# Hybrid trunk block on eight cores: y products a tile later, 12 light chunks a group, load limit on the last 15 chunks

## The edit

In each group the y products of the group before are put one tall tile later (not for the last group); the first norm of y and its transpose move two steps and one step back. The split of a group's third tall chunk goes behind the convolution of the first and the extra steps there. A group takes 12 light chunks, so 8 fewer are left behind the last group (2 instead of 10). The limit on loads in flight holds for loads that begin in the last 15 chunks, and no longer from the first chunk of the SwiGLU block.

```diff
--- before.py
+++ after.py
@@ -76,6 +76,7 @@
 RING = 10 * CHUNK
 LOAD = 2 * CHUNK
 LANDINGS = 12
+TAIL = 15
 IN_FLIGHT = 2 * LOAD
 TURNS = 3
 
@@ -84,7 +85,7 @@
 DT_HALF = (KT // 2 + 1) * SSD_HEADS
 REACH = CONV_TAPS - 1
 FIRST_LIGHTS = 6
-LIGHTS_PER_GROUP = 11
+LIGHTS_PER_GROUP = 12
 
 
 W_Q, W_Z0, W_Z1, W_GA, W_GB, W_PB, W_PA, W_O, W_GU, W_DOWN = 0, 1, 2, 3, 4, 5, 6, 7, 8, 14
@@ -158,9 +159,9 @@
         extra[g, 3].append(("scores_cb", (g,), 1))
         for f in range(4):
             extra[(g, f + 3) if f < 3 else (g + 1, 0)].append(("x_turn", (g, f), 1))
-        extra[g + 1, 1].append(("y", (g,), 0))
-    extra[4, 1].append(("y_norm", (0,), 0))
-    extra[4, 4].append(("y_turn", (0,), 1))
+        extra[g + 1, 2 if g < SSD_GROUPS - 1 else 1].append(("y", (g,), 0))
+    extra[4, 3].append(("y_norm", (0,), 0))
+    extra[4, 5].append(("y_turn", (0,), 1))
     extra[SSD_GROUPS, 1].append(("y_norm", (1,), 0))
     extra[SSD_GROUPS, 2].append(("y_turn", (1,), 1))
     extra[2, 0].append(("q_turn", (), 1))
@@ -175,11 +176,13 @@
             add("tall", g, f, chunk=True)
 
             following = {0: (g, 2), 1: None, FEATS - 1: (g + 1, 0)}.get(f, (g, f + 1))
-            if following and following[0] < SSD_GROUPS:
+            if f and following and following[0] < SSD_GROUPS:
                 add("tall_split", *following)
             add("convolve", g, f)
             for kind, details, turns in extra[g, f]:
                 add(kind, *details, turns=turns)
+            if f == 0:
+                add("tall_split", *following)
             upto = LIGHTS_PER_GROUP * (f + 1) // FEATS
             lights(upto - LIGHTS_PER_GROUP * f // FEATS)
 
@@ -438,12 +441,11 @@
         def _(sp_eng):
             sp_eng.dma_start(rows[0:QUADS], a["rows"]).then_inc(rows_landed, 16)
             sp_eng.dma_start(pack[:], a["pack"]).then_inc(consts_landed, 16)
-            limited = chunk_of["wide", W_GU, 0]
             params = places[chunk_of["wide", W_PA, 0]][0]
             for n, (first, end, at, width, free, begin) in enumerate(loads):
                 if free:
                     sp_eng.wait_ge(chunk_used, free)
-                if first >= limited:
+                if first >= len(places) - TAIL:
                     wait_landed(sp_eng, max(m for m in range(n - 1) if sum(loads[i][3] for i in range(m, n + 1)) > IN_FLIGHT))
                 src = a["weights"][begin:begin + P * width].rearrange("(p c) -> p c", p=P)
                 sp_eng.dma_start(ring[:, at:at + width], src).then_inc(load_landed[n % LANDINGS], 16)
```

## The program it belongs to

```python
def token_mixer(x, ...):
    z, xbc, dt, q, k, v, ga, gb = split(x @ w_in)
    xbc = silu(causal_depthwise_conv(xbc, conv_w, conv_b))      # 4 taps
    xs, bm, cm = split(xbc)                                     # 4096, 8*128, 8*128
    dt = softplus(dt + dt_bias)
    y = ssd_chunked(xs, dt, -exp(a_log), bm, cm) + d_skip * xs  # 8 groups of 8 heads of 64
    y = y * silu(z)
    y_ssd = rms_norm_by_group(y) * ssd_norm_w
    y_att = sliding_window_sink_attention(q, k, v, sinks)
    return (sigmoid(ga) * (y_ssd @ w_pa) + sigmoid(gb) * (y_att @ w_pb)) @ w_o

x = layer_norm(ALPHA * x + token_mixer(x), ln1_g, ln1_b)
x = layer_norm(ALPHA * x + (silu(x @ w_gate) * (x @ w_up)) @ w_down, ln2_g, ln2_b)
```

## Where the time went without the edit

| what | value |
|---|---|
| time, median of 3 runs | 1067.71 us (1062.13 to 1068.65) |
| the profiled execution's own time | 1069.74 us |
| span of the profiled core (slowest) | 1068.0 us; the eight cores 1060.8 to 1068.0 us |
| moved by DMA | 352.60 MB, mean 330 GB/s |
| busy share of the span | PE 70%, DVE 26%, ACT 19% |
| chain that ended last | DMA 64%, PE 25%, DVE 5%, ACT 3% |

### Its profile

One profiled execution on the slowest core, in us unless ns is written; L12 is line 12 of the kernel. 1 busy time (PEld: TensorE's weight loads), 2 busy tenths in 40 slices (PEclk: granted clock), 3 DMA queues, 4 the chain that ended last, 5 costly groups with the idle time before them and its releaser, 6 DMA issues.

```text
span 1068.0 us, 10440 instructions; the slowest of 8 cores (1060.8 to 1068.0 us)
## 1 busy us (share of the span) xinstructions
PE 743.2 (70%) x4453; PEld 378.8 (35%) x4453; DVE 281.7 (26%) x484; ACT 205.0 (19%) x301; POOL 2.3 (0%) x11
## 2 busy tenths in 40 slices
PE   1688699969997999699955665555654554555545
PEld 0345466747775676477510211000100111110001
DVE  1242655556655645374500001000000000000001
ACT  2141443335442534243300100000000000000000
POOL 0000000000000000000000000000000000000000
PEclk9799799989998999799975686656556667566566
DMA  9999999999999999999999999999999999999996
GB/s 274 334 335 339 337 331 334 336 314 322 339 335 339 332 335 339 327 314 336 339 336 334 337 322 330 339 340 336 343 338 332 339 330 332 340 336 344 329 338 242
DMA packets 25549, 352.60 MB, mean 330 GB/s; under 512 B 2840, under 2 KB 3100, under 8 KB 3484
## 3 DMA queue, kind: packets, MB, share of 16 engines
q1 hardware_dynamic: 25504, 351.94, 98.0%
HBM read 351.67 MB, written 0.26 MB: 330 GB/s over the span
## 4 chain that ended last, share of the span: by engine, by line
DMA 64%; PE 25%; DVE 5%; ACT 3%; issue 2%; SPq 0%; DVEq 0%; ACTq 0%
DMA ring_sb<-weights 64%; PE tall_ps L559 9%; PE wide_ps L540 6%; PE tall_ps L561 4%; PE y_ps L668 2%; ACT w_hi_sb L744 2%; DVE conv_sb L917 2%; DVE w_lo_sb L1022 2%; PE turn_ps L596 1%; PE turn_ps L491 1%; PE y_ps L559 1%; DVE conv_sb L910 1%; DVE proj_sb L904 0%; PE wide_ps L526 0%; ACT L782 0%
## 5 line engine op out<-in xcount | busy, mean ns | idle before, releaser
L559 PE MATMUL tall_ps<-x_hl_sb,w_hi_sb 128*128 128x512 f32 x640 | 233.6, 407 | 9.9 <-DVE proj_sb L904 7.3
L540 PE MATMUL wide_ps<-ring_sb,x_t_sb 128*32 128x512 f32 (+1 forms) x768 | 143.0, 886 | 122.5 <-DMA ring_sb<-weights 121.8
L561 PE MATMUL tall_ps<-x_hl_sb,w_lo_sb 128*128 128x256 f32 x640 | 180.6, 282 | 0.0
L1022 DVE TENSOR_TENSOR w_lo_sb<-ring_sb,w_hi_sb 128x1024 fp32r<-128x1024 f32 (+1 forms) x98 | 117.1, 1214 | 211.0 <-ACT w_hi_sb L744 210.7
L559 PEld LDWEIGHTS tall_ps<-x_hl_sb,w_hi_sb 128*128 128x128 f32 x640 | 121.4, 190 | 72.5 <-issue 34.5
L744 ACT ACTIVATE w_hi_sb<-ring_sb 128x1024 fp32r<-128x1024 f32 (+1 forms) x98 | 100.6, 1045 | 151.7 <-DMA ring_sb<-weights 77.5
L561 PEld LDWEIGHTS tall_ps<-x_hl_sb,w_lo_sb 128*128 128x128 f32 x640 | 122.0, 191 | 0.0
L540 PE MATMUL wide_ps<-ring_sb,hidden_t_sb 128*32 128x512 f32 (+1 forms) x360 | 70.8, 927 | 57.1 <-DMA ring_sb<-weights 57.1
L540 PEld LDWEIGHTS wide_ps<-ring_sb,x_t_sb 128*32 128x32 f32 x768 | 26.2, 143 | 235.6 <-DMA ring_sb<-weights 189.1
L540 PE MATMUL wide_ps<-ring_sb,pack_sb 128*32 128x512 f32 x640 | 85.8, 647 | 20.6 <-DMA ring_sb<-weights 20.6
L1096 DVE TENSOR_TENSOR hidden_sb<-gate_h_sb,wide_ps 128x512 f32<-128x512 f32 (+1 forms) x3 | 1.9, 643 | 269.1 <-PE wide_ps L540 269.1
(11 more groups left out here) (166 smaller groups left out, 447.6 us busy)
## 6 DMA issues: line engine op xcount, KB each, us to landing
ring_sb<-weights SPq DMA_DIRECT2D x151, 2048.0 KB, 14.7
ring_sb<-weights SPq DMA_DIRECT2D x15, 1536.0 KB, 9.5
ring_sb<-weights SPq DMA_DIRECT2D x2, 1792.0 KB, 10.9
x_raw_sb<-x_win SPq DMA_DIRECT2D x1, 2048.0 KB, 19.1
ring_sb<-weights SPq DMA_DIRECT2D x2, 1024.0 KB, 10.1
ring_sb<-weights SPq DMA_DIRECT2D x1, 1600.0 KB, 35.1
ring_sb<-weights SPq DMA_DIRECT2D x2, 512.0 KB, 6.7
pack_sb<-pack SPq DMA_DIRECT2D x1, 801.0 KB, 7.1
```

The source lines that it names most:

```text
L540: mm = pe.matmul(wide(w)[OWN * j:OWN * j + OWN, first:first + n], stationary(w, k), weights[:, n * j:n * j + n], start=k == 0 and not resi ...
L559: pe.matmul(bank, hi[:, cols], x.rearrange("p o t -> p (o t)"), start=m == 0 and k == 0, stop=False, skip_group_check=True)
L561: mm = pe.matmul(bank[:, 0:SEQ], lo[:, cols], x[:, 0, :], start=False, stop=m == 1 and k == KT // 2 - 1, skip_group_check=True)
L1022: V.tensor_tensor(w_lo[:, m, 0:n], weights[:, cols], w_hi[:, m, 0:n].bitcast(F32), ALU.subtract).then_inc(lo_done, 1)
```

## Forecast, written ahead of the run

The weight stream was taken as the bound; 6.0 us from the groups plus 1.9 us from the limit made 7.9 us at best, about 6.5 counted, giving 1061 us, 8 times in 10 between 1052 and 1069.

## On the chip

The kernel now needs 1.2% less time.

The changed kernel took 1053.14 us (1051.71 to 1054.21) where the kernel before took 1066.83 us (1062.13 to 1068.65); the ratio is 0.9876, with an interval of 0.985 to 0.9903. That is 13.7 us, 1.2% faster, inside the range of the forecast and over twice the 6.5 us that it counted on. A ratio here leaves out the executions in which the cores of a die were slowed at a lower clock, so it can differ from the quotient of the two medians by some 0.15%.

What follows compares the result with a forecast made beforehand.

Steps and rivals of the forecast that it cites:

- The weight stream is the bound: Where the change acts: 352 MB a core with DMA engines nearly always busy; the end comes when the last bytes have arrived.
- Three slow stretches of the groups, brought to 338 GB/s, give 6.0 us: Groups, 180:240, 240:300 and 420:480 us: from 329, 330 and 321 GB/s to 338, giving 1.6 + 1.4 + 3.0 us.
- TensorE's wait for the copy of the transposed x (x_tm), before the y products, is slack: Groups, before the y products: 29.4 us of waiting, nearly all hidden behind DMA, so slack for the ring, not saved time.
- Twelve light chunks give 3.1 us of cover a group: Each group: 18 MB instead of 17, so the stream has 3.1 us more to cover the same heavy work.
- Lifting the limit is worth 1.9 us: Over some 430 us formerly under the load limit: a gain of 1.5 GB/s on 338, worth 1.9 us.
- A deep queue may let the DMA engines drift apart: Long stage behind the mixer: 338 to about 331 GB/s, 9 us lost, about 1076 us; slower by over 1%: 0.07.

## Looking back

### Why the prediction came out on the right side and too small

The measured gain was 13.7 us, 1066.83 to 1053.14, where about 6.5 were forecast. The main cause is that the weight stream ran faster in the two long stages, 341.4 GB/s in the groups and 342.5 in the SwiGLU block instead of 333.3 and 336.6, with some 3.6 to 4.4 loads under way instead of 2.0 to 2.5. At these rates 11.4 us were won in the groups, 0.2 behind them and 5.2 in the SwiGLU block, and 2.7 lost near the end: 14.1 us beside the 13.7 measured.

That loads in flight raise the rate was tested in a later comparison, in which the changed kernel won 6.6 us (1050.12 beside 1056.71 us). Given a limit of two loads everywhere, with all work and its order the same, it took 1055.54 us: 5.4 us were given back on the slowest core, and about half of 4.5 us in the mean of the cores; the rest is that the cores ended further apart. The rate fell by 3.0 GB/s in the groups and 1.7 in the SwiGLU block. The other traces point the same way. In the SwiGLU block, where the kernels differ in the limit only, two loads ran at 336.6 to 342.3 GB/s in seven traces and the deep queue at 342.5 to 345.4 in four, and the deep queue was ahead by 1.1 to 5.9 in each of four comparisons. In the groups the old order (loads landing in 14.4 to 16.6 us) ran at 333.3 to 340.9 GB/s in five traces, the new one without a limit there (20.3 to 22.6 us) at 341.4 to 343.3 in five. What is not shown is that loads in flight account for all of the 13.7 us: that comparison's rates rose by 8.1 and 5.9 GB/s, roughly three times what the test took away, and no test was made in it.

- **The weight stream is the bound, and where the DMA engines' share is 1.00 it runs at its best, 338 GB/s.** The first half is right: bytes did not change, and the end moved with the rate. The second half is not. The kernel before shows 1.00 at 333 GB/s, the changed kernel 1.00 at 343 (core 4 of each; us, busy times, clock, DMA share, GB/s):

```profile
120.00:180.00 60.00, 55.22 (x361) 38.61 (x360) 35.36 (x68) 21.10 (x33) 0.00 (x0) 0.94 1.00 333
...
360.00:420.00 60.00, 52.76 (x353) 37.79 (x355) 31.42 (x56) 24.06 (x37) 0.00 (x0) 0.94 1.00 343
```

- **Three slow stretches of the groups, brought to 338 GB/s, give 6.0 us.** This is the step that failed: the term of the sum for the groups was too small. It counted three dips, against the best of the stretches that it read, as if no stretch could pass 338. The whole of the groups rose, from a mean of 333.3 to 341.4 GB/s, and that is worth 11.4 us. The 338 of a kernel with few loads in flight was no ceiling.
- **TensorE's wait for the copy of the transposed x (x_tm), before the y products, is slack hidden behind DMA; one tile later it is mostly gone.** Its going is right: 29.4 us became 0.6 us. That this wait sets the rate by itself is not borne out: with only the light chunks added, it was 31.0 to 39.7 us on the eight cores and the groups ran at 340.9 GB/s, while on the same chip the kernel before with only the limit moved had 21.5 to 24.8 us of it and ran at 339.9. The moves do raise the loads in flight: with the moves alone a load of the groups took 20.3 us to land and the groups ran at 343.3 GB/s.
- **Twelve light chunks give 3.1 us of cover a group.** Not borne out. Added alone, where the kernel before took 1049.9 us, they made it 0.5% slower (1055.04 us): the cores' mean span stayed (1045.1 beside 1044.6 us), but they ended further apart, and the wait for the copy grew to 39.7 us on the slowest. With the moves in place and the old limit, 12 chunks and 11 gave the same time (1050.39 and 1049.4 us).
- **Lifting the limit is worth 1.9 us.** The net was near, for a reason that the forecast did not have: at the rates of the first comparison 5.2 us were won in the SwiGLU block and 2.7 lost near the end. There the limit sets in with a full queue. The rate of 960:1030 fell to 327.3 GB/s at a mean share of 0.96, and the DMA queue's longest wait for a landing was 21.1 us, against 6.9 in the kernel before (core 4). With two loads everywhere, so that the queue was short when the last 15 chunks began, that stretch ran at 340.8 GB/s, beside 332.6 for the changed kernel in that comparison. The limit moved alone made no measurable difference in time on two chips (0.9985 both times).
- **A deep queue may let the DMA engines drift apart and the long stage fall to 331 GB/s.** The rate did not fall: without the limit, the SwiGLU block ran at 342.5 to 345.4 GB/s in each of the four traces.

These lines are the DMA queue's own wait for landings near the end, 960:1040, on core 4 of the kernel before and of the changed kernel (us in total, times, longest):

```profile
SPq L391 <- DMA ring_sb<-weights: 71.4, 12, 6.9
...
SPq L394 <- DMA ring_sb<-weights: 55.3, 7, 21.1
```

What stays open. The size of the gain depends on where it is measured: 13.7 us beside a kernel before of 1066.8, 6.6 beside 1056.7. On the chip where the kernel before took 1049.9 us no part gained anything clear of noise, and the whole was not run. Why the kernel before differs by 17 us from one comparison to another was not found. Why more loads in flight raise the rate at the same DMA share, and why the two-load rate itself ranges from 336.6 to 342.3 GB/s in the SwiGLU block, was not tried. The share of each part is open too: order and light chunks alone gave 2.6 us of 1060.2 with an interval that reaches 1, and the limit alone 1.7.

### What to carry to other kernels

Where a stream is the bound, look at the time from issue to landing beside the rate: a busy share of 1.00 with two loads under way need not be the best that the stream can do. Moving a wait of a busy engine can pay through the ring, because places come free earlier and more loads are queued, even where the wait itself was hidden. Look at all cores as well as the slowest: with two loads everywhere over half of what the slowest core lost was that the cores ended further apart. Undo each part on the same chip as the whole, because the level of the kernel before can differ from one comparison to the next by more than the gain.

### What the runs showed of the hardware

- Two loads of 2 MB in flight, 12.3 us each to landing on core 4, moved 336.6 GB/s (mean of eight cores) at a DMA share of 1.00; four to five, 27.1 us each, moved 342.5 GB/s at the same share. In a later comparison two and four to five loads gave 341.3 and 343.0 GB/s, so the price of few loads is not fixed.
- The kernel before took 1066.8, 1056.7, 1060.2 and 1049.9 us in four comparisons, the changed kernel 1053.1 and 1050.1 us in two. In the comparison at 1056.7 us the eight cores of the kernel before ended 9.0 us apart (median over its runs), those of the changed kernel 5.1 us, and 8.8 us with two loads everywhere.
- The Trainium skill, "DMA: Bandwidth & Descriptors", section "Bandwidth", gives each core about 358 GB/s where both cores of an HBM domain stream, and asks for transfers of at least 1 MiB. The traces agree with it as a bound: the best mean of a long stage was 345.4 GB/s, with loads of 2 MB. They also show that the size of a load alone does not settle the rate.
